# Write-backs of convolved channel groups moved from SyncE's queue to ScalarE's, one eviction behind

### What does this kernel compute?

```python
def conformer_conv(h, w1, b1, w_dw, b_dw, ln_g, ln_b, w2, b2):
    u = h @ w1 + b1
    a, g = jnp.split(u, 2, axis=-1)
    u = a * jax.nn.sigmoid(g)
    u = lax.conv_general_dilated(                       # causal, depthwise, width 31
        u, w_dw[:, None, :].astype(u.dtype),
        window_strides=(1,), padding=[(CONV_WIDTH - 1, 0)],
        dimension_numbers=("NWC", "WIO", "NWC"),
        feature_group_count=D_MODEL) + b_dw
    u = jax.nn.silu(layer_norm(u, ln_g, ln_b))
    return u @ w2 + b2
```

### Which lines change?

SyncE issues only the loads. ScalarE issues the write-back of group g-1 after its eviction of group g, and that of the last group after its own eviction. The second parts of chunks 6 and 7 get semaphores of their own.

```diff
+        d_upb = [sem("d_upb%d" % i) for i in range(2)]
+        d_vb = [sem("d_vb%d" % i) for i in range(2)]
...
-        def up_need(c, h):
+        def chunk_need(c):
 
-            return 16 * NG * (c // 3 + 1 + h)
+            return 16 * NG * (c // 3 + 1)
...
                     for g in range(NG):
                         e.dma_start(out=buf[:, g, lo - b0:hi - b0],
-                                    in_=UV[16 * g:16 * (g + 1), c, :, lo:hi]).then_inc(d_up[c % 3], 16)
-
-                def v_store(c, h=0):
-                    buf, b0, lo, hi = conv_part(c, h)
-                    for g in range(NG):
-                        e.wait_ge(act_v.sem, act_v.at["conv", c, g, h])
-                        if g == 0:
-                            e.wait_ge(d_up[c % 3], up_need(c, h))
-                        e.dma_start(out=UV[16 * g:16 * (g + 1), c, :, lo:hi], in_=buf[:, g, lo - b0:hi - b0]).then_inc(d_v[c % 3], 16)
+                                    in_=UV[16 * g:16 * (g + 1), c, :, lo:hi]).then_inc(d_upb[c - 6] if h else d_up[c % 3], 16)
...
-                up_load(0)
-                for c in range(1, NCH):
+                for c in range(NCH):
                     up_load(c)
-                    v_store(c - 1)
                 up_load(6, 1)
-                v_store(7)
                 up_load(7, 1)
-                v_store(6, 1)
-                v_store(7, 1)
...
+                def v_store(c, g, h):
+                    buf, b0, lo, hi = conv_part(c, h)
+                    if g == 0 and h:
+                        e.wait_ge(d_upb[c - 6], 16 * NG)
+                    elif g == 0:
+                        e.wait_ge(d_up[c % 3], chunk_need(c))
+                    e.wait_ge(act_v.sem, act_v.at["conv", c, g, h])
+                    e.dma_start(out=UV[16 * g:16 * (g + 1), c, :, lo:hi], in_=buf[:, g, lo - b0:hi - b0]).then_inc(d_vb[c - 6] if h else d_v[c % 3], 16)
+
                 def conv(s):
                     _, c, g, h = s
...
                     e.activation(buf[:, g, lo - b0:hi - b0], bank_of(s)[:, :hi - lo], AF.Identity,
                                  bias=pv("bdw", c * NG + g)).then_inc(act_v.sem, 1)
+                    if g:
+                        v_store(c, g - 1, h)
+                    if g == NG - 1:
+                        v_store(c, g, h)
```

More of the change, by code:

```diff
@@ L522, in up_load @@
                     if h:
-                        e.wait_ge(d_v[5 % 3], up_need(5, 0))
+                        e.wait_ge(d_v[5 % 3], chunk_need(5))
                     lo, hi = (SPLIT, NB) if h else (0, SPLIT if part else NB)
@@ L589, in w2 @@
                     if h == 1:
-                        e.wait_ge(d_v[(NCH - 1) % 3], up_need(NCH - 1, 0))
+                        e.wait_ge(d_v[(NCH - 1) % 3], chunk_need(NCH - 1))
                     a = NCH // 2
@@ L603, in weights @@
                         for c in range(NCH - 3, NCH):
-                            e.wait_ge(d_v[c % 3], up_need(c, 1 if c >= 6 else 0))
+                            e.wait_ge(d_v[c % 3], chunk_need(c))
+                            if c >= 6:
+                                e.wait_ge(d_vb[c - 6], 16 * NG)
                         e.wait_ge(pe_out.sem, pe_out.at["conv", NCH - 1, NG - 1, 1])
@@ L747, in conv @@
                     if g == 0:
-                        e.wait_ge(d_up[c % 3], up_need(c, h))
+                        if h:
+                            e.wait_ge(d_upb[c - 6], 16 * NG)
+                        else:
+                            e.wait_ge(d_up[c % 3], chunk_need(c))
                         e.wait_ge(dve_cm.sem, dve_cm.at["cm", c, 3])
@@ L891, in square @@
                     if k == "a3":
-                        e.wait_ge(d_v[c % 3], up_need(c, 1 if c >= 6 and j >= 3 else 0))
+                        e.wait_ge(d_v[c % 3], chunk_need(c))
+                        if c >= 6 and j >= 3:
+                            e.wait_ge(d_vb[c - 6], 16 * NG)
                     if k == "f0":
@@ L1148, in halo @@
                     c = s[1]
-                    e.wait_ge(d_up[c % 3], up_need(c, 0))
+                    e.wait_ge(d_up[c % 3], chunk_need(c))
                     if c == 6:
-                        e.wait_ge(d_v[5 % 3], up_need(5, 0))
+                        e.wait_ge(d_v[5 % 3], chunk_need(5))
                     e.tensor_copy(UPB[c - 6][:, :, 0:HALO], UP[c % 3][:, :, SPLIT - HALO:SPLIT]).then_inc(dve_halo.sem, 1)
```

### What does the profiler show before the change?

How to read it: one execution, slowest core, us unless ns; L and a number is a source line. 1 busy time by engine, 2 the same in 40 slices (tenths; PEclk the granted TensorE clock), 3 DMA queues, 4 the chain that set the end, 5 groups by cost and what they waited for, 6 DMA issues and landing times.

```text
span 1456.3 us, 23798 instructions; the slowest of 8 cores (1441.8 to 1456.3 us)
## 1 busy us (share of the span) xinstructions
PE 1297.5 (89%) x8312; PEld 725.3 (50%) x8312; DVE 776.8 (53%) x1255; ACT 517.8 (36%) x918; POOL 40.0 (3%) x73
## 2 busy tenths in 40 slices
PE   1689798577999999999999989789999999999995
PEld 0245565333545555555555455455555555555552
DVE  1257354365866554344445566686544444444677
ACT  1253367557554321011111556786211111111433
POOL 0000000000000000000000000000000000000000
PEclk9799899688999999999999998899999999999998
DMA  7872776682000402946430004042240401200213
GB/s 141 183 166 36 137 136 113 109 162 40 1 1 1 88 1 43 164 93 93 89 68 19 0 7 82 1 88 47 42 88 1 66 0 26 42 1 1 44 48 141
DMA packets 58193, 94.86 MB, mean 65 GB/s; under 512 B 20448, under 2 KB 50272, under 8 KB 51168
## 3 DMA queue, kind: packets, MB, share of 16 engines
q0 software_dynamic: 17104, 67.69, 27.7%
q1 hardware_dynamic: 40976, 25.65, 7.1%
HBM read 144.11 MB, written 8.39 MB: 105 GB/s over the span
## 4 chain that ended last, share of the span: by engine, by line
PE 65%; DVE 10%; DMA 9%; issue 6%; ACT 5%; SPq 3%; DVEq 0%; ACTq 0%; POOL 0%; POOLq 0%
PE ps L783 18%; PE ps L794 18%; PE ps L809 17%; DMA sb<-adaw 4%; DMA sb<-x 3%; DMA sb<-sb 3%; PE ps L722 3%; DVE sb L1169 2%; PE ps L769 2%; SPq L527 2%; DVE sb L1083 1%; PE ps L755 1%; PE ps L741 1%; PE ps L738 1%; PE ps L823 1%
## 5 line engine op out<-in xcount | busy, mean ns | idle before, releaser
L1169 DVE SCALAR_TENSOR_TENSOR sb<-ps,sb 128x416 f32<-128x416 f32 (+2 forms) x560 | 347.4, 638 | 33.2 <-PE ps L769 9.9
L783 PE MATMUL ps<-sb 128*128 128x416 bf16 (+2 forms) x1760 | 355.4, 343 | 6.4 <-ACT sb L947 4.8
L809 PE MATMUL ps<-sb 128*128 128x416 bf16 (+2 forms) x1760 | 347.0, 336 | 9.3 <-DVE sb L1169 4.7
L794 PE MATMUL ps<-sb 128*128 128x416 bf16 (+2 forms) x1760 | 352.1, 341 | 0.0
L1163 DVE TENSOR_TENSOR sb<-ps,sb 128x416 bf16<-128x416 f32 (+2 forms) x220 | 128.5, 584 | 408.1 <-PE ps L794 372.5
L979 ACT ACTIVATE sb<-ps 128x416 f32<-128x416 f32 (+2 forms) x220 | 112.1, 510 | 566.9 <-PE ps L783 566.3
L783 PEld LDWEIGHTS ps<-sb 128*128 128x128 bf16 x1760 | 168.9, 97 | 149.0 <-issue 12.6
L794 PEld LDWEIGHTS ps<-sb 128*128 128x128 bf16 x1760 | 168.9, 96 | 144.6 <-issue 3.0
L809 PEld LDWEIGHTS ps<-sb 128*128 128x128 bf16 x1760 | 168.6, 97 | 144.7 <-issue 15.9
L902 ACT ACTIVATE sb<-sb 128x416 bf16<-128x416 f32 (+5 forms) x240 | 120.1, 537 | 108.6 <-DVE sb L1169 50.3
L947 ACT ACTIVATE sb<-sb 128x416 bf16<-128x416 f32 (+2 forms) x120 | 85.8, 729 | 52.8 <-DVE sb L1097 52.8
(11 more groups left out here) (66 smaller groups left out, 711.8 us busy)
## 6 DMA issues: line engine op xcount, KB each, us to landing
sb<-adaw POOLq DMA_DIRECT2D x24, 1024.0 KB, 10.8
sb<-wg POOLq DMA_DIRECT2D x8, 1024.0 KB, 10.0
sb<-wu POOLq DMA_DIRECT2D x8, 1024.0 KB, 16.0
sb<-wd POOLq DMA_DIRECT2D x8, 1024.0 KB, 20.6
sb<-x SPq DMA_DIRECT2D x4, 1664.0 KB, 17.4
sb<-w POOLq DMA_DIRECT2D x6, 1024.0 KB, 15.5
y<-sb SPq DMA_DIRECT2D x3, 1664.0 KB, 6.2
sb<-sb SPq DMA_DIRECT2D x48, 65.5 KB, 3.2
```

Of the source, the lines that this page charges most:

```text
L783: m = e.matmul(cols(pair_banks(s)[0], n), ring[slot_of(L, p)][0][:, kc, fi * 128:(fi + 1) * 128], uv(k, j, kc), start=kc == 0, stop=kc == ...
L794: m = e.matmul(cols(pair_banks(s)[1], n), ring[slot_of(L, p)][1][:, kc, fi * 128:(fi + 1) * 128], uv(k, j, kc), start=kc == 0, stop=kc == ...
L809: m = e.matmul(bank_of(s)[:, :n], ring[slot_of(L, p)][2][:, fi, do * 128:(do + 1) * 128], z[:, fi, :n], start=fi == 0, stop=fi == nf - 1)
L1169: e.scalar_tensor_tensor(xv(k, j, c), cols(bank_of(s), n), gate, xv(k, j, c), ALU.mult, ALU.add).then_inc(dve_x.sem, 1)
```

### How fast was the old version?

| | |
|---|---|
| median of 3 runs | 1455.9 us |
| profiled execution, its own time | 1457.87 us |
| its span, slowest core | 1456.3 us |
| spans of the eight cores | 1441.8 to 1456.3 us |
| TensorE busy | 1297.5 us (89%) |
| VectorE busy | 776.8 us (53%) |
| ScalarE busy | 517.8 us (36%) |
| loads into `UP` and write-backs: issues | 80 and 80, from 131.3 to 272.5 us |

### What was predicted before the run?

The prediction took TensorE's order of work, interrupted by waits for transfers, to bound the convolution stage. A gain of about 8 us against a cost of about 6 us gave 1454 us, range 1440 to 1472 us.

### Faster or slower?

Change in run time: +0.61%.

The kernel takes 1466.55 us where the kernel before takes 1455.3 us (medians of 7 runs each on one chip); the ratio is 1.0061, with a 95% interval of 1.0043 to 1.0078. Now and then an execution of either kernel falls into a slower state, in which the cores of one die show a lower clock; every ratio here compares the other executions, so it is not the quotient of the medians. The change makes the kernel slower, by 0.6%.

The account below looks back on a forecast made before the run.

Parts of the forecast that it names:

- an issue costs 0.2 us a group: ScalarE's evictions in the convolution: each write-back issue runs mostly under the preceding eviction, leaving an estimated 0.2 us per group.
- 3 us on the path from 193 to 230 us: Convolution, where ScalarE is busy 29.55 of 37 us: the issues of 24 groups add some 3 us.
- 2 to 3 us in the chain from the last chunks to the first layer-norm: Squares stand behind evictions on ScalarE there, so the issues were to add 2 to 3 us.
- The gain of about 8 us: Convolution: loads no longer queue behind stores on SyncE, removing about 8 us of TensorE's transfer waits and slow group.
- the wait ahead of chunk 3: TensorE's wait at 192.81 us, to be removed with the slow group behind it: 2.6 + 1.4 us.
- the waits of the second parts: TensorE's waits at 253.93 and 262.46 us, late in the convolution: perhaps 4 us to be saved.
- The longest wait, ahead of chunk 1: TensorE's 8.64 us wait at 164.14 us: was to stay, its load already being issued ahead of every store.
- the way to the slow side that was named: Each issue holds ScalarE 0.64 us or longer when DMA queues are full: about 1486 us; slower by over 2%: 0.08.

### Why was the prediction wrong?

**The main cause.** In these runs ScalarE did not go on to its next instruction while it issued a DMA: behind none of the 640 issues of the eight cores did the instruction that follows it in the program begin before it had ended. Each issue of a write-back takes 0.555 us at the median, and in the last two chunks of the convolution, which are evicted in two parts of shorter columns, it turned a group of about 0.32 us into one of 0.73 us. The evictions of the four parts of these chunks stretch over 27.2 us instead of 11.0 us, and the second projection starts 8.6 us later on the mean of the cores. With the 32 write-backs of these chunks alone on ScalarE the kernel was slower by the same 0.57% (the whole change: 0.61%); with these 32 back on SyncE and the other 48 on ScalarE no difference clear of noise was left in the time of the slowest core (ratio 1.0011, interval 0.9994 to 1.0029); and with all real write-backs on SyncE and 32 idle issues of the same length on ScalarE it was slower by 0.79% (interval 0.49 to 1.08%).

The Trainium skill, Perfetto Trace Analysis, section "DMA Instruction — HWDGE (DVE, Sync)", says that the issuing sequencer is free for its next instruction only after the descriptors have been generated and its semaphore increments made. The trace agrees: the next eviction began 0.10 us or more after an issue had ended.

**The step that failed: an issue costs 0.2 us a group, because it runs under the eviction.** The prediction took this for all groups and put 3 us on the path from 193 to 230 us, where ScalarE is busiest, and 2 to 3 us in the chain from the last chunks to the first layer-norm. For the groups of 258 columns the size was right: a group went from 0.53 us (2.14 us for four) to 0.73 us, and up to chunk 5 that fitted into ScalarE's slack: the cores reached chunk 6 no later than before. (The 3 us had no ground in the prediction's own rows: 24 groups at 0.2 us are 4.8 us, and ScalarE was idle for 7.5 us there.) But an issue of 0.555 us hides only what the eviction lasts. The evictions of 154 and 104 columns take 0.39 and 0.35 us each, and eight of 154 columns in a row took 0.32 us each, so there it costs 0.41 us a group. Beside that the last group of each part was followed by two issues in a row, 1.2 us. The mis-sized term is ScalarE's extra time in the last two chunks: 16 us measured, where 0.2 us for each of 32 groups would be 6.4 us. In the chain from there to the second projection, 2 to 3 us had been put and 8.7 us were measured (from the first group of chunk 6: 53.7 us before, 62.4 us after).

**How it reached the path.** In two halves. The time to the first statistics of the layer-norm grew by 4.3 us: TensorE has four banks of PSUM for these groups and waited for evictions, 2.36 us at the longest in chunk 7 on the profiled core, whose sigmoid and evictions came late because ScalarE was behind from chunk 6. From there to the second projection another 4.3 us: the squares of chunks 6 and 7 stand on ScalarE behind eight evictions with their issues, so the statistics broke off for 0.75 us. TensorE had waited 0.46, 0.35 and 1.18 us just ahead of them; from 257.9 to 264.4 us its granted clock was 0.51, the 1.2 GHz level, where the same matmuls before had 1.00, and eight of them took 2.87 instead of 1.51 us. This is more than a detail, and the prediction had no term for it: on the mean of the cores the 16 matmuls of these statistics ran at 0.53 where they had 0.82, and took 5.5 us instead of 3.7 us, with 0.8 us more of waiting among them. Before, a low stretch lay ahead of them, in the second part of chunk 6 (0.53 on the profiled core, after a wait of 3.88 us); its place has 0.96 after, but there the evictions set the pace. The last part's issues then stood ahead of the layer-norm's activations, for 1.0 us more on the profiled core.

**The gain of about 8 us.** Half of it was to come from the wait ahead of chunk 3 with the slow group behind it, half from the waits of the second parts. The wait ahead of chunk 3 did go: the profiled core after reached chunk 6 3.4 us earlier than the one before. But only three of eight cores had waited there for 2.5 us or more, and on the mean a core reached chunk 6 after 85.7 us instead of 85.8 us from its first group. Of the 1.4 us that this wait took on the mean, 0.9 us went into a longer wait ahead of chunk 1 (7.6 us before, 8.5 us after; 9.0 us with the early write-backs alone on ScalarE, and 7.6 to 8.4 us in the kernels that leave them on SyncE). Whether the second queue caused that is not shown. The waits of the second parts, which were to give 4 us, were replaced: from 225 to 300 us the convolution of the profiled cores waited 7.2 us for transfers and 2.3 us for evictions before, and 1.7 us for transfers and 8.0 us for evictions after. Earlier loads gave nothing there, since the evictions ended last.

**What was right.** The longest wait, ahead of chunk 1, stayed (8.64 and 8.96 us on the profiled cores). And the way to the slow side that was named, ScalarE held for each issue, is what happened, though at all times and not only with full DMA queues, and at 11 us by the medians and not at 30, since the chunks up to 5 had slack. 1466.55 us lies inside the range given, but a small gain had been forecast: the cost had been put at 6 us and the gain at 8 us, and by the second projection the cores had lost 8.6 us net and had kept nothing of the gain. That the range still held the time owes something to its width.

**What stays open.** In the two profiled executions the mean span of the cores grew by 10.2 us, the stretch explained by 8.6 us. The rest lies behind the start of the second projection, where the programs issue the same work and one execution of each kernel took 1166.3 to 1169.3 us on the mean of its cores; 1167.2 us before and 1169.1 us after are not told apart from that scatter. Why the granted clock fell in the statistics was not tested by a run. And the 48 early write-backs on ScalarE alone, with a mean span 2.2 us longer over 9 executions against 21 of the kernel before, seem to cost a little; where is open.

### What carries over to other kernels?

A DMA issued from ScalarE cost it the issue's time less what the instruction ahead of it covered, so compare 0.55 us with the shortest instruction it follows, not with the mean. Count this where the engine next is on the path: here 48 issues in a stage with slack cost about 2 us of the mean span, and 32 in the last two chunks about 9 us. A wait that TensorE gets in exchange may cost more than its length: here the matmuls behind such waits ran at the lower clock. Idle issues of the same form, added to the kernel before, price such a move before the data's path is touched.

### What did the runs show of the hardware?

An issue's length differed with where it writes: 128 rows to SBUF took 0.55 us at least on ScalarE's queue, 128 rows to memory 0.326 us, with rows of 32 and 64 bytes. The bytes of a row made no difference: rows of 32 bytes, of 104 columns and of 258 columns (516 bytes) to SBUF all took 0.55 us. Why an issue to memory is shorter is not shown.

Some issues took far longer than 0.55 us. The last two of the convolution took 2.64 us together from 273.00 us on the profiled core of the kernel after, and 1.20 to 2.64 us over its eight cores, with ScalarE's layer-norm behind them; in the run with issues of the same form to memory the pair took 3.70 us. GpSimd began to issue five loads of weights about then (272.77 us in the kernel after), but these alone do not explain it: with the late write-backs alone on ScalarE the pair took 1.20 us on all eight cores, though the same loads began some 0.2 us ahead of it. Single issues of 1.0 us and more are also found far from those loads, such as one of 1.45 us at 245.76 us on the same core of the kernel after. The cause stays open.

The Trainium skill, DMA: Bandwidth & Descriptors, section "Issuing engines are not separate DMA queues", says that issuing on several engines saves only the sequencer time of the issue, which is usually small beside the transfer. That holds here too: an issue took 0.555 us, and the write-back landed 2.9 us after its issue (medians of the kernel after). But small beside the transfer was not small beside the engine's own work: 0.555 us is more than the 0.39 us of the eviction ahead of it.
